# Gated feed-forwards: one product of 512 columns over both halves of the features, summed by VectorE, in place of two products of 256

**Trace summary.** The page is one execution under the profiler, slowest core; times in us unless marked ns, Lnnn a source line. Parts: engine busy times, 40 slices in busy tenths (PEclk is TensorE's granted clock), DMA queues, the critical chain, the costliest instruction groups (busy, mean ns, idle before and its releaser), DMA issues.

```text
span 2776.9 us, 43587 instructions
## 1 busy us (share of the span) xinstructions
PE 2717.2 (98%) x17204; PEld 2407.3 (87%) x17204; DVE 1864.2 (67%) x2051; ACT 1244.8 (45%) x1594; POOL 636.5 (23%) x519
## 2 busy tenths in 40 slices
PE   8999999999999999999999999999999999999998
PEld 8997789999979999998799888888888878888887
DVE  6875765577767876665766657666766767665765
ACT  4443444444445445445444454434534454444443
POOL 5953310068645861000100100000000420000000
PEclk9999999999999999999999999999999999999999
DMA  8754145567527665443354435535553435543552
GB/s 300 256 200 155 47 165 191 196 219 269 187 94 263 252 245 212 181 144 122 130 203 182 166 115 206 206 126 184 225 198 135 147 135 222 200 132 112 209 207 91
DMA packets 126992, 501.89 MB, mean 181 GB/s; under 512 B 11168, under 2 KB 12480, under 8 KB 93488
## 3 DMA queue, kind: packets, MB, share of 16 engines
q1 hardware_dynamic: 112768, 450.40, 44.6%
q0 software_dynamic: 14128, 50.18, 5.2%
HBM read 499.48 MB, written 1.06 MB: 180 GB/s over the span
## 4 chain that ended last, share of the span: by engine, by line
PE 90%; DVE 5%; ACT 2%; issue 1%; DMA 1%; POOL 1%; DVEq 0%; SPq 0%; POOLq 0%; ACTq 0%
PE duo L1242 9%; PE duo L1250 9%; PE duo L1243 9%; PE duo L1333 8%; PE duo L1337 8%; PE duo L1341 8%; PE duo L1240 8%; PE duo L1249 4%; PE duo L1668 3%; PE duo L1669 3%; PE duo L1673 3%; PE duo L2213 1%; PE duo L2214 1%; PE duo L2215 1%; DVE in_lo L366 1%
## 5 line engine op out<-in xcount | busy, mean ns | idle before, releaser
L366 DVE TENSOR_TENSOR in_lo<-ring_in,in_hi 128x2048 fp32r<-128x2048 f32 x295 | 699.6, 2372 | 353.7 <-ACT in_hi L359 353.4
L359 ACT CAST in_hi<-ring_in 128x2048 fp32r<-128x2048 f32 (+1 forms) x293 | 555.7, 1897 | 245.9 <-PE duo L1673 123.2
L366 DVE TENSOR_TENSOR down_lo<-ring_down,down_hi 128x1024 fp32r<-128x1024 f32 (+1 forms) x196 | 337.9, 1724 | 29.3 <-ACT down_hi L359 29.3
L1422 ACT CAST hid_hi<-act 128x256 fp32r<-128x256 f32 (+1 forms) x196 | 93.3, 476 | 418.0 <-DVE act L1508 347.7
L359 ACT CAST down_hi<-ring_down 128x1024 fp32r<-128x1024 f32 (+1 forms) x196 | 260.2, 1328 | 44.3 <-PE duo L1341 44.3
L1242 PE MATMUL duo<-feat,in_hi 128*128 128x256 f32 (+1 forms) x1056 | 257.4, 285 | 5.3 <-ACT in_hi L359 3.4
L1333 PE MATMUL duo<-down_hi,hid_hi 128*128 128x512 f32 x984 | 256.9, 393 | 1.2 <-ACT hid_hi L1422 1.2
L1243 PE MATMUL duo<-feat,in_hi 128*128 128x256 f32 (+1 forms) x1056 | 255.4, 283 | 0.0
L1337 PE MATMUL duo<-down_lo,hid_hi 128*128 128x512 f32 x984 | 253.6, 389 | 0.0
L1341 PE MATMUL duo<-down_hi,hid_lo 128*128 128x512 f32 x984 | 253.1, 389 | 0.0
L1240 PE MATMUL duo<-feat,in_hi 128*128 128x512 f32 x1024 | 250.8, 395 | 0.0
(11 more groups left out here) (520 smaller groups left out, 5434.3 us busy)
## 6 DMA issues: line engine op xcount, KB each, us to landing
ring_in<-in_ffn_in SPq DMA_DIRECT2D x196, 1024.0 KB, 6.4
ring_down<-in_ffn_down SPq DMA_DIRECT2D x132, 512.0 KB, 3.6
ring_down<-in_ffn_down SPq DMA_DIRECT2D x64, 1024.0 KB, 4.8
mod_w<-in_w_ada POOLq DMA_DIRECT2D x72, 512.0 KB, 4.7
ring_in<-in_sb_w_qkv SPq DMA_DIRECT2D x24, 1024.0 KB, 5.2
ring_in<-in_conv_w_in SPq DMA_DIRECT2D x12, 1024.0 KB, 5.3
ring_in<-in_gla_w_in SPq DMA_DIRECT2D x12, 1024.0 KB, 5.1
ring_in<-in_nsa_w_in SPq DMA_DIRECT2D x10, 1024.0 KB, 5.1
```

The lines of the kernel that those rows point to most:

```text
L359: act.copy(hi[:, s, 0:n], raw[:, s, 0:n]).then_inc(hi_ready.sem, 1)
L366: dve.tensor_tensor(lo[:, s, 0:n], raw[:, s, 0:n], hi[:, s, 0:n].bitcast(F32), ALU.subtract).then_inc(lo_ready.sem, 1)
```

**Old kernel.**

| what | value |
|---|---|
| time, median of 3 runs | 2776.45 us |
| profiled execution: its time, its span | 2778.81 us, 2776.9 us |
| TensorE busy | 2717.2 us (98%), 17204 products |
| TensorE weight loads busy | 2407.3 us (87%) |
| VectorE busy | 1864.2 us (67%) |
| ScalarE busy | 1244.8 us (45%) |
| GpSimd busy | 636.5 us (23%) |
| granted TensorE clock | 0.993 |
| chain that ended last | PE 90%, DVE 5%, ACT 2% |
| gate scaling (L1466) of three successive units, in the layer without GpSimd work | starts at 475.63, 484.03 and 492.43 us |
| hid_lo (L1495), same layer | 0.42 us |

**Task.**

```python
D_MODEL, SEQ, DEPTH, D_FF = 1024, 256, 2, 2816

def swiglu(x, w_gu, w_down):
    g, u = jnp.split(x @ w_gu, 2, axis=-1)
    return (jax.nn.silu(g) * u) @ w_down

def first_block(x, ...):
    for i in range(DEPTH):
        x = x + 0.5 * swiglu(rmsnorm(x, ffn1_norm[i]), ffn1_w_gu[i], ffn1_w_down[i])
        h = rmsnorm(x, mix_norm[i])
        ...
        x = x + y
        x = x + 0.5 * swiglu(rmsnorm(x, ffn2_norm[i]), ffn2_w_gu[i], ffn2_w_down[i])
    return rmsnorm(x, final_norm)

def squared_relu_mlp(xn, w_up, w_down):
    return jnp.square(jax.nn.relu(xn @ w_up)) @ w_down
```

**Patch.** In the four gated feed-forwards of the first block, the high weights are multiplied once with 512 columns (256 of the features' high half, 256 of their low half) into a PSUM bank of their own for gate and up each, in place of two products of 256 columns into the same 256 columns. VectorE adds the two halves of both banks with one reduction into SBUF; the gate scaling and the product of gate and up then read SBUF where they read PSUM before. The row of reciprocal norms is spread through bank 0 in place of bank 6.

```diff
-        self.feat2_hi = placed("feat2_hi", at, F32R, KC, TOKENS)
-        self.feat2_lo = placed("feat2_lo", at + 4 * KC * TOKENS, F32R, KC, TOKENS)
+        self.feat2 = placed("feat2", at, F32R, 2, KC, TOKENS)
+        self.feat2_hi, self.feat2_lo = self.feat2[:, 0], self.feat2[:, 1]
...
+        self.wide = self.late_scale and not self.shifted
+        self.feat_pair = before.feat_pair if self.wide else None
...
-        self.spread_bank = 0 if self.shifted else 6
-        self.jo0 = core.joined.plan(0 if silu else n)
+        self.spread_bank = 0
+        self.jo0 = core.joined.plan(n if self.wide or not silu else 0)
...
     def _out(self, j, h):
         k = self.k
-        if not self.silu:
+        if not self.silu or self.wide:
             return k.bank[4 + 2 * j + h]
...
     def _high(self, pe, j, h, c, opens):
 
         k, out, (hi, lo) = self.k, self._out(j, h), self._weights(j, h, c)
-        if not self.silu:
-            pe.matmul(out.rearrange("p (s n) -> p s n", s=2), hi, k.feat[:, :, c, :], start=opens, stop=False, skip_group_check=True)
+        if not self.silu or self.wide:
+            pair = self.feat_pair if self.wide else k.feat
+            pe.matmul(out.rearrange("p (s n) -> p s n", s=2), hi, pair[:, :, c, :], start=opens, stop=False, skip_group_check=True)
             return
         pe.matmul(out, hi, self.feat_hi[:, c, :], start=opens, stop=False, skip_group_check=True)
         pe.matmul(out, hi, self.feat_lo[:, c, :], start=False, stop=False, skip_group_check=True)
...
+        if self.wide:
+            out = out[:, 0:TOKENS]
         return pe.matmul(out, lo, self.feat_hi[:, c, :], start=False, stop=(c == KC - 1), skip_group_check=True)
...
-        up, whole, hi = k.bank[4 + j][:, 512 - n:512], k.act[:, j, 0:n], k.hid_hi[:, j, 0:n]
-        if self.late_scale:
-            if isinstance(m, int) and m + j == 0:
-                dve.wait_ge(k.rrow_ready.sem, self.rr0 + 1)
-            dve.wait_ge(k.in_used.sem, m + (self.u0 + j + 1))
-            dve.tensor_tensor(whole, k.bank[4 + j][:, 0:n], self.rrow, ALU.mult).then_inc(k.gate_scaled.sem, 1)
+        whole, hi = k.act[:, j, 0:n], k.hid_hi[:, j, 0:n]
         if not self.silu:
             self._square(dve, m, j)
             return
+        joined = k.act[:, j, n:2 * n]
+        dve.wait_ge(k.in_used.sem, m + (self.u0 + j + 1))
+        if not isinstance(m, int) or m + j >= 2:
+            dve.wait_ge(k.hid_ready.sem, m + (self.hd0 + j - 1))
+        dve.tensor_reduce(k.act[:, j, :].rearrange("p (h n) -> p h n", h=2), k.duo[2 + j][:, :, :].rearrange("p h (s n) -> p h n s", s=2),
+                          AX.X, ALU.add).then_inc(k.joined.sem, 1)
+        if isinstance(m, int) and m + j == 0:
+            dve.wait_ge(k.rrow_ready.sem, self.rr0 + 1)
+        dve.wait_ge(k.joined.sem, m + (self.jo0 + j + 1))
+        dve.tensor_tensor(whole, whole, self.rrow, ALU.mult).then_inc(k.gate_scaled.sem, 1)
         dve.wait_ge(k.act_ready.sem, m + (self.ac0 + j + 1))
-        dve.tensor_tensor(whole, whole, up, ALU.mult).then_inc(k.raw_ready.sem, 1)
+        dve.tensor_tensor(whole, whole, joined, ALU.mult).then_inc(k.raw_ready.sem, 1)
         self._hand_over(dve, m, j, whole, hi)
```

More of the change, by code:

```diff
@@ L593, in __init__ @@
             self.feat_hi, self.feat_lo = core.feat2_hi, core.feat2_lo
+            self.feat_pair = core.feat2
         elif for_silu or moves:
             self.feat_hi, self.feat_lo = core.feat_near[:, 0], core.feat_near[:, 1]
+            self.feat_pair = core.feat_near
         self.t0, self.h0, self.l0 = core.turned.plan(KC), core.turn_hi.plan(KC), core.turn_lo.plan(KC)
@@ L1249, in _low @@
             return pe.matmul(out[:, 0:TOKENS], lo, k.feat_hi[:, c, :], start=False, stop=(c == KC - 1), skip_group_check=True)
+        if self.wide:
+            out = out[:, 0:TOKENS]
         return pe.matmul(out, lo, self.feat_hi[:, c, :], start=False, stop=(c == KC - 1), skip_group_check=True)
     def _opens(self, h, c):
-        return c == 0 and (h == 0 or self.shifted or not self.silu)
+        return c == 0 and (h == 0 or self.shifted or self.wide or not self.silu)
     def _hidden(self, pe, m, j):
```

**After the run.** The edit cost 4.7% of the run time.

The kernel with the change takes 2912.51 us (median of 4 runs, 2908.3 to 2913.97) against 2775.95 us before on the same chip: 136.6 us slower, a ratio of 1.0474 with a 95% interval of 1.0461 to 1.0487. The prediction had the direction right; the time lies above its range.

A forecast was written before the change was run, and what follows sets the result against it. TensorE set the pace before; VectorE was to become the bound in three gated layers beside GpSimd. Some 30 us each, minus TensorE's gain, give 80 us more: 2856 us predicted, range 2815 to 2900, slower with chance 0.90.

The forecast's parts named there:

- little to gain on TensorE, nothing to spare on VectorE: Gated layers: TensorE gains about 0.1 us a unit; beside GpSimd, VectorE waited for it only 1.0 us in ten units.
- The recurrence it named: Hidden cast through splits, gate, Silu and product to hidden cast; VectorE's added reduction lengthens it by 1.22 us each.
- two SBUF operands make an operation wait for GpSimd: Gate scaling and product, now reading SBUF alone, take longer until GpSimd is done: 5 to 20 us more a layer.
- another 0.4 to 0.9 us for each of the two: Extra time of gate scaling and product each, reading SBUF alone until GpSimd is done; 5 to 20 us a layer.
- three layers at some 30 us, minus what TensorE gains, give 80 us: Total loss: some 30 us in each of three gated layers where GpSimd sums, less TensorE's gain, 80 us.
- The reduction was counted for about 18 units at 1.2 us: In each gated layer beside GpSimd, the reduction lengthens about 18 units by 1.2 us: 20 us a layer.
- The gain of TensorE, 9 us: Wider products in the four gated layers save TensorE about 0.1 us a unit, 9 us over 88 units.
- the layer without GpSimd: Gated layer where GpSimd is idle: the reduction uses up the recurrence's spare 1.36 us; the layer comes out about even.
- The strongest way to the other side: Lagging units have slack in flight to swallow the reduction, leaving only the gain: 2768 us; faster by over 0.2%, chance 0.06.

**Why the prediction was right in direction and wrong in size.**

**The main cause.** While GpSimd sums the modulation weights in three of the four gated layers, the recurrence through VectorE and ScalarE became longer than TensorE's unit of 8.4 us. The 39 units that run beside GpSimd took 10.8 to 11.9 us on the mean of a layer, which adds 116 us; the kernel's median rose by 136.6. Once GpSimd is done, a unit takes 8.24 us. Two things lengthen the recurrence: the added reduction, 1.22 us a unit, and the gate scaling and the product, which now read two SBUF operands and took 1.96 and 1.42 us in place of 0.42 (between 80 and 160 us), waiting for GpSimd. With GpSimd's sums left out the changed kernel takes 1.0041 times the kernel before, in place of 1.0474 times. Neither part is the whole: with the gate scaling and the product put back on PSUM operands it is 1.0346 times, and with the reduction cut to one column but the SBUF operands kept 1.0383 times.

**Right: little to gain on TensorE, nothing to spare on VectorE.** The prediction saw that the columns stay the same, that the gain is small, and that VectorE waited for TensorE only 1.0 us in ten units in the layers beside GpSimd. That row carried the direction. The recurrence it named (hidden cast, next input split, next down split, gate, Silu, product, hidden cast) is the one that the chain of waits follows after the change; in the unit shown here it holds no TensorE at all:

```profile
133.78 1.21 DVE down_lo L366
135.00 1.15 DVE act L1476
...
136.16 2.54 DVE act L1481
...
138.73 0.42 ACT act L1409
...
139.18 1.60 DVE act L1483
...
140.80 0.41 ACT hid_hi L1429
```

(The chain of the first layer after: start us, us, what.)

**Right: two SBUF operands make an operation wait for GpSimd.** The prediction read this from hid_lo, 1.31 us beside GpSimd, against 0.41 us for an operation that reads PSUM, and put 0.4 to 0.9 us on each of the two operations that move to SBUF. The mechanism is as it said: with PSUM operands the two took 424 and 421 ns beside the same GpSimd work, and with GpSimd's sums left out 426 and 425 ns from SBUF: operand place and GpSimd both have to be there. The price was too small: beside GpSimd, between 80 and 160 us, the gate scaling took 1.54 us more than the undisturbed 0.426 us, and the product 0.99 us more.

The Trainium skill, page "SBUF — State Buffer", section "Who interferes with whom", states this rule: a VectorE instruction with two SBUF inputs contends with a GpSimd instruction that reads SBUF, one with at most one SBUF input outside the two-port modes does not, a reduction never does, and the order of issue decides which of the two is blocked. By that rule the trace agrees: the gate scaling that began 0.09 us after GpSimd's addition took 2.53 us and ended 0.28 us after it, and the 88 reductions took 1.207 to 1.224 us wherever they stood. The recorded starts do not always tell which came second: the product that began 0.18 us before a GpSimd operation was the one that took longer, 1.59 us.

**Wrong: the size of the waits, and with it the sum per layer.** The step that failed is the term "another 0.4 to 0.9 us for each of the two", 5 to 20 us a layer, in the sum "three layers at some 30 us, minus what TensorE gains, give 80 us". The three layers grew by 43, 38 and 47 us.

- The waits. The two operations took 1.54 and 0.99 us longer beside GpSimd (between 80 and 160 us), which made 28 to 31 us a layer (19.4 and 11.6 us in the first). Part of it came back as shorter waits of other operations: in the first layer down_lo fell from 36.5 to 27.7 us and hid_lo from 30.5 to 27.2.
- The reduction was counted for about 18 units at 1.2 us, 20 us a layer. The duration was right. The count was too high, though the prediction had said that GpSimd is done sooner in units: only 13, 14 and 12 units run beside GpSimd, and the reductions after that lengthen no unit. What made the sum too small is the price of a unit beside GpSimd: 3.0 us on the mean (116 us over 39 units), where the prediction's 30 us over 18 units are 1.7. The reduction also costs more than it lasts: with the gate scaling and the product put back on PSUM operands, a unit beside GpSimd still took some 1.7 us longer than 8.4, and down_lo took 45.3 us in the first layer, against 36.5 before the change.
- The end of a layer stood at nothing. There the last down products wait 4.2 to 4.5 us for a hidden cast in each of the three layers.
- The gain of TensorE, 9 us, was subtracted in units that TensorE no longer bounds, where it is worth nothing. It was too large as well: 0.04 us a unit by the starts of the products (3.77 to 3.73 us), not 0.1 us as carried over from the squared layers. With the reduction cut to one column, the layer without GpSimd took 175.4 us against 175.7: 0.3 us a layer, not 2.

**Nearly right: the layer without GpSimd.** It was called even, and it is 4.3 us longer. TensorE runs its units there at 8.37 us, but at the end its last down products wait 3.7 us for a hidden cast. VectorE's unit, 8.21 to 8.42 us with the reduction, is as long as TensorE's, so VectorE does not make up what it lags behind. With the reduction cut to one column its first units took 7.15 to 7.37 us, it caught up, and the wait was gone.

**The strongest way to the other side did not come about.** Slack in flight would have had to swallow the reduction, at 2768 us. It was not there from the start of the layer: after the change TensorE is busy for only 31.4 of the 36 us from 24 to 60 us.

**Left open.** Why the two costs, 96 us with the reduction alone and 107 us with the SBUF operands alone, make 132 together was read from where the waits stand and not tested by itself: GpSimd's work in a layer is fixed, and a wait spared in one operation is partly met in the next. With each product of 512 columns made as two of 256, the third layer took 5.3 us longer in the one execution that was profiled; the difference lies in units beside GpSimd, and its cause is open.

**What to carry to other kernels.**

Before work is moved from a full engine to one that looks free on the average (VectorE was 67% busy), read in each stage who waits for whom: 1.0 us of waiting in ten units says that the recurrence through the "free" engine is already as long as the bound there, and that what is added to it lengthens the unit: the reduction of 1.22 us alone cost some 1.7 us a unit beside GpSimd, and nothing once GpSimd was done. An operand that moves from PSUM to SBUF is a change of its own: beside a GpSimd that reads SBUF, a VectorE operation of 0.43 us took 1.96 us. Such a price is read, and counted, over the units that run beside the other engine alone; over the whole layer the mean was 1.29 us. And a gain in pace that is borrowed from another stage (0.1 us a unit, where 0.04 came) is to be checked against the very stage before anything is paid for it.

**What the runs showed of the hardware that was not expected.**

GpSimd and VectorE fell into step. The reduction leaves GpSimd free to start its addition, so the gate scaling behind it meets an addition that has just begun: it took 2.53 us in the unit from 134 to 146 us of the first layer. With the reduction cut to one column the gate scaling waited less (860 ns on the mean, against 1293), and in_lo waited more (3143 ns, against 2570).

TensorE's granted clock fell where it waited. Windows of the kernel after (columns as above), in the first layer while GpSimd works, and after it is done at 168.7 us:

```profile
24.00:60.00 36.00, 31.37 (x160) 26.10 (x158) 29.96 (x19) 12.46 (x15) 28.25 (x17) 0.95 0.68 258
...
140.00:170.00 30.00, 24.36 (x105) 19.79 (x106) 27.55 (x15) 10.37 (x11) 25.49 (x16) 0.89 0.51 181
170.00:200.00 30.00, 29.59 (x160) 25.23 (x159) 21.75 (x24) 12.02 (x15) 0.00 (x0) 1.00 0.48 181
```

A mean of 0.89 between 140 and 170 us means that part of the stretch ran at the lower of the two levels, 1.2 GHz, behind waits of up to 4.8 us; from 170 to 200 us, at 1.00, it is 2.4 GHz. So TensorE's busy time rose (from 175.7 to 188.6 us in the first layer) with fewer instructions, and a reader who goes by busy time would look for the loss there. The one wait of VectorE for TensorE before the 88 reductions, 1.1 us, says that it isn't.
